# Three-pass output projection in the second mixer, early value blocks, and rows picked by products in the experts' first turn

## The diff under test

The second mixer's output projection computes its first block as before and the next three in three passes. The second layer's last two value blocks are computed in the first layer, between routing and the experts, and kept in device memory. The router's logits are added up tile by tile from activations without the norm, during the output projection; the norm's factor is applied to the logits and to the token rows. The sorted list gives each expert one block, in order, and experts with over 128 rows get more at the end, so the first two experts' weights are requested before the plan. In each layer's first turn the rows are picked out of on-chip memory by products with a matrix of zeros and ones. The scatter stays, for the other turns.

```diff
 # second mixer's output projection, TensorE
-                        project_pe(pe, B_COUT + b, 1, hT, T)
+                        if b == 0:
+                            project_pe(pe, B_COUT, 1, hT, T)
+                        else:
+                            project_split_pe(pe, B_COUT + b, 1, K_COUT, x_lo_c)
...
-                project_pe(pe, fx + 6, 2, memn[L], M, tokens_out=True)
+                    project_pe(pe, fx + 6, 2, memn[0], M, tokens_out=True)      # L == 0 only
 # ScalarE
+                    act.wait_ge(S("c_done"), CHEADS)
+                    act.wait_ge(S("mem_in"), 144)
+                    for t in range(DT):
+                        high_tile_act(act, t)
 # VectorE
-                    drain_residual(dve, B_COUT)
+                    high_part(dve, 0, B_COUT + 1)
+                    for t in range(DT):
+                        low_tile_dve(dve, K_COUT, t, x_lo_c)
+                    drain_residual(dve, B_COUT, 1, 0)
+                    high_part(dve, 0, B_COUT + 2)
+                    drain_residual(dve, B_COUT + 1, 2, 2)
+                    dve.wait_ge(S("w_split"), BEFORE[fx + 8])
+                    split_weights_dve(dve, fx + 8)
+                    drain_residual(dve, B_COUT + 3, 1, 6)
 # GpSimd
+                    split_weights_pool(pool, B_COUT + 1, 3)
 # last value blocks, first layer
+        def v1_pe(pe):
+            pe.wait_ge(S("mem_in"), 80)
+            pe.wait_ge(S("norm_rstd"), N_FFN[0] + 1)
+            for b in range(2):
+                for h in range(2):
+                    for k in range(DT):
+                        mm = nc.tensor.matmul(bank[6 + b][:, h * M:h * M + M], v1_mem[:, k, h * P:h * P + P], v1_weights[b][:, k, :],
+                                              start=(k == 0), stop=(k == DT - 1))
+                mm.then_inc(S("v1_ready"), 1)
 # router, between the blocks of the attention's output projection
-                        norm_pe(pe, N_FFN[L], T, [2 * b - 2, 2 * b - 1])
-                norm_pe(pe, N_FFN[L], T, [DT - 2, DT - 1])
+                        router_pe(pe, L, [2 * b - 2, 2 * b - 1])
+                router_pe(pe, L, [DT - 2, DT - 1])
+        def router_pe(pe, L, tiles):
+            for k in tiles:
+                pe.wait_ge(S("norm_done"), DT * WHOLE[N_FFN[L]] + k + 1)
+                for t in range(CH):
+                    lg_mm = nc.tensor.matmul(bank[4][:, 20 * t:20 * t + 20], chunks(hF[:, k, :])[:, t, :], wge[:, k, :], ...)
+                pe.wait_ge(S("norm_squared"), DT * N_FFN[L] + k + 1)
+                for t in range(CH):
+                    mm = nc.tensor.matmul(bank[7][:, t:t + 1], chunks(work[:, k, :])[:, t, :], ones[:, 0:1], ...)
 # the plan, VectorE: a block for each expert, more after block 15
-            step(nc.vector.tensor_scalar(nblk, cnt, 0.0, None, ALU.is_gt))
+            step(nc.vector.tensor_scalar(nblk, cnt, float(P), None, ALU.is_gt))
...
+            for t in range(CH):
+                step(nc.vector.tensor_scalar(picks(chosen2, t), first_rows, row12[:, 4 + t:5 + t], None, ALU.is_equal))
+                ins = nc.vector.scalar_tensor_tensor(out=picks(chosen, t), in0=first_rows, scalar=row12[:, t:t + 1],
+                                                     in1=picks(chosen2, t), op0=ALU.is_equal, op1=ALU.add)
+            ins.then_inc(S("m_routed"), 1)
...
 # the first turn, TensorE
+            if L == 0:
+                v1_pe(pe)
             pe.wait_ge(S("m_plan"), 2 * L + 2)
...
+                def rows_picked():
+                    pe.wait_ge(S("m_routed"), 4 * (L + 1))
+                    for k in range(DT):
+                        to = xbank[k // 4][k // 2 % 2][:, (k % 2) * 2 * P:(k % 2 + 1) * 2 * P]
+                        for t in range(CH):
+                            mm = nc.tensor.matmul(to, htok[:, t, k * P:k * P + P], picks(chosen, t), start=(t == 0), stop=(t == CH - 1))
+                        if k % 4 == 3:
+                            mm.then_inc(S("m_xt_ready"), 1)
...
+            turn(0, True)
+            with pe.Fori(1, turns) as i:
+                turn(i, False)
 # the DMA queue: weights of the first two experts
+            sp.wait_ge(S("w_split"), BEFORE[o_proj + 3] + 1)
+            w13_in(0, 0)
+            sp.wait_ge(S("tile_ready1"), o_proj + 4)
+            w2_in(0, 0)
+            w13_in(1, 1)
+            w2_in(1, 1)
+            sp.wait_ge(S("m_plan"), 2 * L + 2)
```

More of the change, by code:

```diff
@@ L44 @@
 C_IOTA = C_SEL + 8 * P
-C_WTS = C_IOTA + ITEMS
+C_ROW = C_IOTA + ITEMS
+C_WTS = C_ROW + 2 * P
 C_EPS = C_WTS + 4
@@ L109, in build @@
         x_lo = over("x_lo", [P, DT, T], at_h)
+        x_lo_c = over("x_lo_c", [P, DT, T], at_proj + 4 * T * 16)
         extra = ring[:, RING:6, :].rearrange("p a (b n) -> p (a b) n", n=T)
@@ L276, in split_stream_dve, with project_split_pe @@
                                                op0=ALU.mult, op1=ALU.subtract).then_inc(S("x_split"), 1)
-        def project_split_pe(pe, first, count, k):
+        def project_split_pe(pe, first, count, k, low=x_lo):
             def body(i, b):
@@ L290, in body @@
                         nc.tensor.matmul(bk[:, :], wh[:, t, sl], x_hi[:, t, :], start=(t == 0), stop=False)
-                        nc.tensor.matmul(bk[:, :], wh[:, t, sl], x_lo[:, t, :], start=False, stop=False)
+                        nc.tensor.matmul(bk[:, :], wh[:, t, sl], low[:, t, :], start=False, stop=False)
                         mm = nc.tensor.matmul(bk[:, :], wl[:, t, sl], x_hi[:, t, :], start=False, stop=(t == DT - 1))
@@ L1666, in xattn_pe, with v1_act @@
             out(3)
-            pe.wait_ge(S("x_o"), XH * L + 1)
+            pe.wait_ge(S("x_high"), DT * K_XO[L] + 2)
+        hF = proj[:, 16:24, :]
+        v1_mem = proj[:, 8:12, :].rearrange("p a (x n) -> p (a x) n", n=M)
+        v1_weights = [proj[:, 24 + 4 * b:28 + 4 * b, :].rearrange("p a (x n) -> p (a x) n", n=M) for b in range(2)]
+        v1_out = gates[:, 0:2, :]
+        def v1_pe(pe):
[7 more added lines that the diff above has]
+                mm.then_inc(S("v1_ready"), 1)
+        def v1_act(act, step):
+            for b in range(2):
+                act.wait_ge(S("v1_ready"), b + 1)
+                step(nc.scalar.activation(v1_out[:, b, :], bank[6 + b][:, :], ACT.Copy))
+            act.dma_start(v1_d, v1_out.rearrange("p a n -> p (a n)")).then_inc(S("mem_in"), 16)
         htok = proj[:, 0:8, :].rearrange("p (t a) n -> p t (a n)", a=2)
@@ L1719, in load, with picks @@
             def load(l):
-                return eng.value_load(pairs_i[:, l:l + 1], min_val=2, max_val=ITEMS // 2)
+                return eng.value_load(pairs_i[:, l:l + 1], min_val=NE // 2, max_val=ITEMS // 2)
             return load(L), (load(0) if L else 0)
-        cmp = W[6][:, 0:ITEMS * NE].rearrange("p (i e) -> p i e", e=NE)
+        EXTRA = ITEMS - NE
+        cmp = W[6][:, 0:EXTRA * NE].rearrange("p (i e) -> p i e", e=NE)
         wts = con[:, C_WTS:C_WTS + 4]
         iota = con[:, C_IOTA:C_IOTA + ITEMS]
+        first_rows = con[:, C_ROW:C_ROW + 2 * P]
+        rcol, lnc = small[:, 952:956], small[:, 956:960]
+        more, tmp64b = small[:, 960:976], W[7][:, 0:64].rearrange("p (t e) -> p t e", e=NE)
+        chosen, chosen2 = ([W[i][:, :], W[i + 1][:, :]] for i in (8, 10))
+        def picks(buf, t):
+            return buf[t // 2][:, (t % 2) * 2 * P:(t % 2 + 1) * 2 * P]
         def back_bank(t, half):
@@ L1777, in moe_dve @@
             step(nc.vector.tensor_tensor(gate2, gate1, e2, ALU.mult))
-            dve.wait_ge(S("m_logits"), 3 * L + 3)
-            cnt = bank[5][:, 64:80]
-            step(nc.vector.tensor_scalar(nblk, cnt, 0.0, None, ALU.is_gt))
-            for b in range(1, CH):
+            dve.wait_ge(S("m_logits"), 2 * L + 2)
+            ranks, cnt = bank[5][:, 0:64].rearrange("p (t e) -> p t e", e=NE), bank[5][:, 64:80]
+            step(nc.vector.tensor_scalar(nblk, cnt, float(P), None, ALU.is_gt))
@@ L1783, in moe_dve @@
+            for b in range(2, CH):
                 step(nc.vector.scalar_tensor_tensor(out=nblk, in0=cnt, scalar=float(P * b), in1=nblk, op0=ALU.is_gt, op1=ALU.add))
             step(nc.vector.tensor_tensor_scan(incl_b, ones[:, 0:NE], nblk, 0.0, ALU.mult, ALU.add))
-            step(nc.vector.tensor_tensor(rowbase, incl_b, nblk, ALU.subtract))
-            step(nc.vector.tensor_tensor(cmp, incl_b.unsqueeze(1).broadcast_to([P, ITEMS, NE]),
-                                         iota.unsqueeze(2).broadcast_to([P, ITEMS, NE]), ALU.is_le))
@@ L1788, in moe_dve @@
[L1788 to L1794, removed]
@@ L1795, in moe_dve @@
-            step(nc.vector.tensor_scalar(rowbase, rowbase, float(P), None, ALU.mult))
-            step(nc.vector.tensor_tensor(tmp64, bank[5][:, 0:64].rearrange("p (t e) -> p t e", e=NE),
-                                         rowbase.unsqueeze(1).broadcast_to([P, CH, NE]), ALU.add))
+            step(nc.vector.tensor_tensor(more, incl_b, nblk, ALU.subtract))
```

(120 more changed lines are left out.)

72 lines of the change are left out of this document (45 added, 27 removed).

## What the kernel has to compute

```python
x = x + mixer(rms_norm(x))                 # second layer: hgrn2(...) @ w_out
k, v = split(rms_norm(mem) @ wkv)          # 256 memory rows; does not depend on x
x = x + softmax(q @ k.T / 16) @ v @ wo     # q = rms_norm(x) @ wq, 4 heads
h = rms_norm(x)
group = argmax(h @ w_group + b_group)      # 4 groups
top2 = top_k(softmax((h @ w_expert + b_expert)[group]), 2)   # 4 experts in a group
x = x + sum over top2 of gate * ((silu(h @ w1[e]) * (h @ w3[e])) @ w2[e])   # 16 experts, hidden 256
```

## Where the time went without the edit

| what | us |
|---|---|
| median of 3 runs | 1922.1 (1921.89 to 1924.26) |
| the profiled execution: own time / span | 1924.91 / 1923.0 |
| TensorE busy with products | 1697.7 (88% of the span) |
| VectorE / ScalarE / GpSimd busy | 878.2 / 501.3 / 462.6 |
| second mixer's output projection, first product | 1440.64 |
| first layer: first expert product (L1926) | 879.75 |
| second layer: first scatter of rows issued (L2000) | 1677.15 |
| second layer: first expert product of turns 1 and 2 | 1702.61 and 1725.44 |
| granted clock of TensorE, 1655 to 1699 / 1699 to 1722 | 0.66 / 0.92 |

### One profiled run, no edit

The page is one execution under the profiler, slowest core; times in us unless marked ns, Lnnn a source line. Parts: engine busy times, 40 slices in busy tenths (PEclk is TensorE's granted clock), DMA queues, the critical chain, the costliest instruction groups (busy, mean ns, idle before and its releaser), DMA issues.

```text
span 1923.0 us, 21107 instructions
## 1 busy us (share of the span) xinstructions
PE 1697.7 (88%) x7932; PEld 1230.8 (64%) x7932; DVE 878.2 (46%) x1346; ACT 501.3 (26%) x870; POOL 462.6 (24%) x288
## 2 busy tenths in 40 slices
PE   7999987699988999957999699989969999669994
PEld 4778775488856877734444588868854686334443
DVE  2878674544455115231222424789960243312223
ACT  4233235544331202210000303344540113100002
POOL 1434340243303012110000144457630031000001
PEclk9999988799989999978999799989989999879997
DMA  5222800000003332029997522211103320199984
GB/s 203 88 73 98 265 2 1 0 1 1 2 1 125 116 110 88 1 77 354 362 365 304 197 88 90 107 44 67 45 25 113 115 81 7 32 354 371 362 344 153
DMA packets 43772, 251.47 MB, mean 131 GB/s; under 512 B 4016, under 2 KB 8624, under 8 KB 26160
## 3 DMA queue, kind: packets, MB, share of 16 engines
q1 hardware_dynamic: 31392, 204.29, 29.3%
q0 software_dynamic: 7696, 29.36, 4.3%
q10 hardware_dynamic: 4608, 16.78, 2.1%
HBM read 207.94 MB, written 40.89 MB: 129 GB/s over the span
## 4 chain that ended last, share of the span: by engine, by line
PE 74%; DVE 13%; ACT 5%; issue 4%; DMA 3%; POOL 2%; DVEq 0%; ACTq 0%; SPq 0%; POOLq 0%
PE banks L1926 12%; PE banks L290 9%; PE banks L292 9%; PE banks L291 9%; PE banks L1936 6%; PE banks L221 4%; PE banks L374 3%; PE banks L393 3%; PE banks L218 2%; PE banks L180 2%; PE banks L1943 2%; PE banks L382 1%; DVE work L499 1%; DVE ring L1307 1%; PE banks L1625 1%
## 5 line engine op out<-in xcount | busy, mean ns | idle before, releaser
L260 POOL TENSOR_TENSOR w_lo<-ring,w_hi 128x2048 fp32r<-128x2048 f32 x46 | 216.6, 4709 | 628.2 <-DVE w_hi L248 586.4
L290 PE MATMUL banks<-x_hi,w_hi 128*128 128x512 f32 x816 | 329.6, 404 | 23.5 <-DVE x_lo L275 15.4
L291 PE MATMUL banks<-x_lo,w_hi 128*128 128x512 f32 x816 | 321.0, 393 | 0.0
L292 PE MATMUL banks<-x_hi,w_lo 128*128 128x512 f32 x816 | 320.9, 393 | 0.0
L1926 PE MATMUL banks<-ring,proj 128*128 128x512 f32 x512 | 226.7, 596 | 0.0
L290 PEld LDWEIGHTS banks<-x_hi,w_hi 128*128 128x128 f32 x816 | 155.5, 191 | 62.1 <-DVE w_lo L238 21.1
L291 PEld LDWEIGHTS banks<-x_lo,w_hi 128*128 128x128 f32 x816 | 155.5, 191 | 35.5 <-issue 3.6
L292 PEld LDWEIGHTS banks<-x_hi,w_lo 128*128 128x128 f32 x816 | 155.2, 190 | 33.2
L1926 PEld LDWEIGHTS banks<-ring,proj 128*128 128x128 f32 x512 | 95.2, 191 | 109.3 <-issue 107.2
L343 DVE TENSOR_TENSOR proj<-banks,rstd 128x512 f32<-128x512 f32 (+1 forms) x78 | 53.5, 688 | 194.5 <-PE banks L292 172.1
L1936 PE MATMUL banks<-ring,work 128*128 128x512 f32 x256 | 115.1, 592 | 0.0
(11 more groups left out here) (409 smaller groups left out, 2857.6 us busy)
## 6 DMA issues: line engine op xcount, KB each, us to landing
ring<-in_wst SPq DMA_DIRECT2D x71, 1024.0 KB, 4.9
ring<-in_moe SPq DMA_DIRECT2D x32, 2048.0 KB, 9.7
ring<-in_moe SPq DMA_DIRECT2D x32, 1024.0 KB, 11.3
proj<-sorted_rows SPq DMA_DIRECT2D x32, 512.0 KB, 4.5
sorted_rows<-proj ACTq DMA_DIRECT2D x32, 512.0 KB, 9.2
sorted_rows<-con POOLq DMA_DIRECT2D x1, 12288.0 KB, 54.8
xT<-in_x SPq DMA_DIRECT2D x4, 512.0 KB, 8.7
out_x<-hT SPq DMA_DIRECT2D x8, 256.0 KB, 2.2
```

Source lines behind the costliest of these rows:

```text
L260: nc.gpsimd.tensor_tensor(w_lo[side(b)][:, :], ring[:, b % RING, :], w_hi[side(b)][:, :], ALU.subtract).then_inc(S("w_split"), 1)
L290: nc.tensor.matmul(bk[:, :], wh[:, t, sl], x_hi[:, t, :], start=(t == 0), stop=False)
L291: nc.tensor.matmul(bk[:, :], wh[:, t, sl], x_lo[:, t, :], start=False, stop=False)
L292: mm = nc.tensor.matmul(bk[:, :], wl[:, t, sl], x_hi[:, t, :], start=False, stop=(t == DT - 1))
```

## On the chip

Faster: a run takes 1.6% less time than it did.

The changed kernel takes 1891.41 us (median of 4 runs, 1887.13 to 1893.12), beside 1921.99 us before: a ratio of 0.9842, 95% interval [0.9826, 0.9859], so 30.6 us less. The forecast was 1878 us, 44 us less; the measured time lies near the upper end of its range.

What follows compares the result with a forecast made beforehand. The prediction took TensorE to bound all three places changed. It summed 25 us (second mixer), 10 us (second layer's head) and 9 us (first layer's head) to 44 us saved: 1878 us, range 1862 to 1895.

Steps and rivals of the forecast that it cites:

- the second mixer's part: Second mixer, output projection to queries: forecast to save 25 us of the 44 us.
- the new heads: Attention's output projection to first expert product: forecast to save 10 us in the second layer and 9 us in the first.
- Three-pass blocks: Second mixer's output projection: 10.88 us per block instead of 13.73 us, so three blocks save 8.5 us.
- Value blocks and weight split off the path: Second mixer, before the queries: 13.83 us of value blocks and most of the 4.0 us weight split leave the path.
- the wait for the activations' split: Second mixer: queries now wait for the activations to be split, charged at some 1.5 us against the saving.
- Router's narrow products: Experts' heads: 64 products, each with its weight load, at 0.15 to 0.2 us, cost 3 to 6 us more than the norm's.
- early logits: Experts' heads: logits grow during the output projection; the saving, given no size, is mostly eaten by the router's 64 products.
- Picked rows instead of the trip through memory: Experts' heads: 32 products with 256 columns, priced at 13.83 us, replace the way through memory, starting when the plan is complete.
- Value blocks cost the first layer's head 1 us: First layer's head: moved blocks fill part of TensorE's idle time but delay picked rows, so 9 us saved, against 10.
- A ninth turn: Experts: an empty expert's block could need another turn of 23 us per layer, 1924 us if both; slower overall had chance 0.04.
- early weights: Experts' heads: weights of the first two experts were to arrive well ahead; no separate size given.

## Review

### Why the prediction was half right

The direction held and 1891.4 us lies inside 1862 to 1895 us, but a gain of 44 us was forecast and 30.6 us came. The main cause of what was measured: the second mixer's part carried almost all of it, 25.9 us when it ran alone beside the old experts' heads (1895.5 us, ratio 0.9867 [0.9838, 0.9896]), while the new heads (from the end of the attention to the first expert product, once a layer) took from TensorE about as much as they saved it. That the time fell inside the range is in part luck: the heads brought 2 us by the trace and some 4 to 5 us by the times where 19 were forecast, and the range was wide enough to hold such a miss.

- **Three-pass blocks, forecast 8.5 us: right by the trace.** With the projection unsplit it took 8.3 us more between the projection's first product and the end of the norm, and the kernel 6.8 us more (1898.2 us).

- **Value blocks and weight split off the path, forecast 16.3 us net of the wait for the activations' split: low.** The gap from norm to queries was 17.8 us and is zero now, so the 1.5 us that I charged were not there. A further 2.6 us came that I had not seen: before, TensorE stood still for 4 us during the weight split and then ran the first 5.4 us of the queries at a granted clock of 0.53; after, there is no pause and the clock there is 1.00. Queries up to the first scores took 24.4 us before and 21.8 after. Some 1.4 us more is chance: the first unsplit block took 15.6 us in this execution, 15.5 to 17.0 in those of other kernels in which it was not changed, as the clock there rose sooner or later. In all the trace shows 30.2 us where I summed 25; the part alone, timed, was worth 25.9 us, with an interval of 20 to 31.

- **Router's narrow products, forecast 3 to 6 us more than the norm's: the step that failed, with the picked rows.** The new head adds up the router's logits and the norm's sums with 64 products of 20 or 1 columns. They cost 11.7 us more in the second layer and 14.8 in the first, and that is what the early logits saved: routing begins 0.6 us behind the last product instead of 12.2. Two things make it up. At full clock each product takes 0.22 us, not 0.15 to 0.2: 64 of them lengthen the stretch from 57.4 to 64.8 us (read with 128 columns, where the clock stays up), 7.4 us a layer. No row stood behind the 0.15 to 0.2 us; the trace of the kernel before had one with another value, four full-precision products of 128 columns in 0.89 us, 0.22 us each (line 1478, eight records). The clock did the rest, 4.3 us in the second layer and 7.4 in the first, a term that the forecast did not have. Where it falls varies: in three other kernels with the same narrow products this rest was 3.0 to 5.8 us a layer. During and behind most groups of products with 20 or 1 columns the granted clock falls to or towards the half level (0.51, 0.53 and 0.60 in three stretches of the first layer, 0.54 behind the first group of the second, but 1.00 behind its second group), though TensorE is shown busy without a break. With 128 columns in the same products and nothing else changed the clock stays at 1.00, and the kernel takes 1881.8 us, 9.6 us less. The kernel with 128 columns and rows from memory has 1.00 there too, so the columns did it; by what means, no run shows.

  The Trainium skill, "TensorE: Matmul & The Clock Gate", in "LDWEIGHTS (loading the stationary operand)", has a weight load take its number of columns divided by 1.2, in ns: 107 ns for 128. Here a full-precision product has two loads, 0.21 us as an estimate by that rule. The trace agrees with 0.22 us from product to product, whether 1, 20 or 128 columns follow; the records of the single loads are 0.19 us long and overlap.

- **Picked rows instead of the trip through memory: mis-sized.** The products' price was right in the first layer (13.8 us); in the second they take 16.7 us, as they begin after 12 us of waiting (granted clock 0.68 from 1631.6 to 1651, 0.84 over the products). What they replaced was worth less. I compared them with a scatter that landed 9.7 us after its issue. With the first experts' weights already on chip it lands in 4.8 to 6.1 us, and with those weights requested late again it is back at 9.7 to 10.6. Moreover the products start only when the whole plan is done, 8 us after the row numbers, while a scatter starts at once. In the second layer the way from row numbers to first expert product is 24.6 us with products and 20.9 us through memory. With the first turn's rows read from memory and nothing else changed, the kernel took 1887.5 us, equal to or a little better than the change. Its heads were 9.5 us shorter in sum, but 4.2 us of that lie ahead of routing, where the two kernels are the same and only the clock fell at other moments; 5.4 us lie behind it, and that is what picked rows cost more than rows from memory. In the profiled executions the kernel is 6.3 us shorter (1883.5 against 1889.8 us): 3.2 us are lost between the two layers' heads (687.3 against 684.0 us), half a microsecond of it in the first 12 expert products, which begin at a lower clock after TensorE's pause.

- **Value blocks cost the first layer's head 1 us: no cost is seen.** From the counts' product to the first expert product pass 28.1 us with them and 28.8 us in the second layer without them: they fill a wait, and the picked rows behind them run at full clock (13.8 us against 16.7). This compares the two layers; no run left the value blocks out.

- **A ninth turn: did not come.** Both layers have eight turns, as before.

The forecast size was within reach, but only partly by the way that was forecast. With 128 columns in the router's products and the first turn's rows read from memory, the kernel took 1872.7 us, ratio 0.9766 [0.9738, 0.9793], 44.9 us under the kernel before on its chip, and the heads were 10.1 and 10.2 us shorter than before. So early logits and early weights pay as hoped; picking rows by products, which the forecast counted among the gains, does not.

### What to carry to other kernels

Price a narrow product by its weight load, and look at the granted clock behind a run of them: where columns are free, filling them up to what the load takes anyway can be worth more than any saving of work. Before replacing a transfer, measure it as it will be after the change's other parts, without the transfers that shared its time. Independent products are well placed where TensorE waits: here they showed no cost, and what followed ran at full clock. A difference between two profiled executions is worth splitting into the part that the edit touches and the part that it does not: here the untouched part differed by up to 3 us a layer, through the clock alone.

### What the runs showed of the hardware

- The granted clock fell while TensorE was shown busy throughout: 0.60 over 11.35 us of products with 1 and 20 columns, busy 11.35 us. The same products with 128 columns: 1.00. It did not fall behind every such group: 1.00 from 1610.78 to 1614.00. A busy share of 100% does not say that the clock holds.
- Eight scatters of 512 KB landed 4.2 us after issue in the median with the experts' weights already on chip, and 9.4 and 9.7 us (first and second layer) with these weights requested beside them. The Trainium skill, "DMA: Bandwidth & Descriptors", in "Queues, rings and completion order", says that each DMA engine takes turns between the queues that have work for it; the longer landing agrees with that, though no run here shows the turns themselves.
